# Paged attention on Trainium2: the page table held on chip and bounded by VectorE, both page numbers of a pair read by one register load

## The diff under test

The whole page table, 8 rows of 64, is loaded once into a tile `table_in` of one partition. DVE clips it with one instruction (minimum with the last page's number, maximum with 0) into `table`. SP, after issuing two small loads, waits for that, and copies the first row from `table` into `row_next` by a DMA from SBUF to SBUF. The rows of each round come from `table` in the same way, with the sequence number as an offset on the source. In `load_pages` the two numbers of a pair, which lie side by side, are read by one call that loads both and leaves out the check at run time; their order is then reversed, as before.

```diff
--- before.py
+++ after.py
@@ -883,6 +883,7 @@
         ident = keep["ident"]
         NX, NW = 4, 4
         row_last, row, row_next = (m.sb(n, [1, NPG], I32) for n in ("row_last", "row", "row_next"))
+        table, table_in = m.sb("table", [1, NS, NPG], I32), m.sb("table_in", [1, NS, NPG], I32)
         qf, kf = m.sb("qf", [P, 2, CH]), m.sb("kf", [P, 2, CH])
 
         qhh, qlb, khl, kh1 = (m.sb(n, [P, T], F32R) for n in ("qhh", "qlb", "khl", "kh1"))
@@ -913,6 +914,7 @@
         Q_B, S_B = 6, 7
 
         row_loaded, waited = m.sem("row_loaded"), m.sem("waited")
+        table_loaded, table_ready = m.sem("table_loaded"), m.sem("table_ready")
         loaded, consts, wide_set = m.sem("loaded3"), m.sem("consts3"), m.sem("wide_set")
         bias_now_ready = m.sem("bias_now_ready")
         bias_rounded, bias_cut, bias_ready, b_filled = (m.sem(n) for n in ("bias_rounded", "bias_cut", "bias_ready", "b_filled"))
@@ -931,6 +933,7 @@
         own_ready, col_ready, col_copied, att_stored = (m.sem(n) for n in ("own_ready", "col_ready", "col_copied", "att_stored"))
 
         cache = {x: A[x][0].rearrange("g s h d -> g s (h d)") for x in ("cache_k", "cache_v")}
+        NPAGES = min(cache[x].shape[0] for x in cache)
         LAGS = 5
         K_END = NKK
         VG = 2 * PP
@@ -958,9 +961,11 @@
 
             @block.sync
             def _(sp):
-                sp.dma_start(row_next[:], A["page_table"][0:1, :]).then_inc(row_loaded, 16)
+                sp.dma_start(table_in[:], A["page_table"][:, :].rearrange("(o b) r -> o b r", o=1)).then_inc(table_loaded, 16)
                 sp.dma_start(bias_all[:], A["sb_bias"].to_broadcast([P, H])).then_inc(loaded, 16)
                 sp.dma_start(qsT[:], A["qT"].rearrange("(j p) n -> p j n", p=P)[:, :, T:NT]).then_inc(loaded, 16)
+                sp.wait_ge(table_ready, 1)
+                sp.dma_start(row_next[:], table[:, 0, :]).then_inc(row_loaded, 16)
                 sp.wait_ge(row_loaded, 16)
 
                 def load_qk(b, c):
@@ -984,8 +989,11 @@
 
                 def load_pages(which, ring, sem, row, n, free):
 
-                    at = [NPG - 1 - (n * PP + k) for k in range(PP)]
-                    pages = [sp.value_load(row[0:1, r:r + 1], min_val=0, max_val=cache[which].shape[0] - 1) for r in at]
+                    low = NPG - (n + 1) * PP
+                    _, ids = nc.values_load_multi_w_load_instructions(
+                        row[0:1, low:low + PP], engines=[mybir.EngineType.SP], min_val=0, max_val=NPAGES - 1,
+                        skip_runtime_bounds_check_because="DVE has put every id of the table between 0 and the last page")
+                    pages = ids[::-1]
                     if free is not None:
                         sp.wait_ge(*free)
                     for k, page in enumerate(pages):
@@ -1007,7 +1015,7 @@
                 def round_(b, first, last):
                     tables = [(row, b)] + [(row_last, b - 1)] * (not first) + [(row_next, b + 1)] * (not last)
                     for place, seq in tables:
-                        sp.dma_start(place[:], A["page_table"][bass.ds(seq, 1), :]).then_inc(row_loaded, 16)
+                        sp.dma_start(place[:], table[:, bass.ds(seq, 1), :].rearrange("o b r -> o (b r)")).then_inc(row_loaded, 16)
 
                     sp.wait_ge(row_loaded, 48 if first else b * 48 + (32 if last else 48))
                     sp.nop().then_inc(waited, 1)
@@ -1161,6 +1169,8 @@
             @block.vector
             def _(dve):
                 tt, ts, stt = dve.tensor_tensor, dve.tensor_scalar, dve.scalar_tensor_tensor
+                dve.wait_ge(table_loaded, 16)
+                ts(table[:], table_in[:], NPAGES - 1, 0, ALU.min, ALU.max).then_inc(table_ready, 1)
                 dve.wait_ge(loaded, 32)
                 dve.wait_ge(consts, 9)
                 for g in range(VG):
```

## The computation

```python
page_table = jax.random.permutation(ks[7], n_phys)[:n_used].reshape(DEC_BATCH, n_pages).astype(jnp.int32)
...
k_past = cache_k[l][page_table].reshape(bs, n_past, N_ATT_HEADS, HEAD_DIM)
v_past = cache_v[l][page_table].reshape(bs, n_past, N_ATT_HEADS, HEAD_DIM)
...
    z = jnp.einsum('bqhd,bkhd->bhqk', q.astype(jnp.float32), k.astype(jnp.float32)) * (HEAD_DIM ** -0.5)
    z = z + bias.astype(jnp.float32)[None, :, None, None]
    mask = k_pos[None, :] < q_pos[:, None]
    log_keep = jnp.where(mask, jax.nn.log_sigmoid(-z), 0.0)
    later = lax.cumsum(log_keep, axis=3, reverse=True) - log_keep
    w = jnp.where(mask, jnp.exp(jax.nn.log_sigmoid(z) + later), 0.0)
    return jnp.einsum('bhqk,bkhd->bqhd', w, v.astype(jnp.float32)).astype(v.dtype)
```

## The kernel as it stood

| | |
|---|---|
| time, median of 3 runs | 4127.91 us (4125.93 to 4132.65) |
| the profiled execution: its own time | 4125.38 us |
| its span, first to last instruction | 4123.6 us |
| the attention stage in the span | about 734 to 2083 us |
| a round of it (first product of round 1 to that of round 7, a sixth) | 164.6 us |
| mean granted clock of PE | 0.921 of full speed |
| busy over the whole span | PE 86%, DVE 50%, ACT 34%, POOL 12% |
| page transfers, K and V | 512 + 512 of 256 KB |

### One profiled run, no edit

One profiled execution on the slowest core, in us unless ns is written; L12 is line 12 of the kernel. 1 busy time (PEld: TensorE's weight loads), 2 busy tenths in 40 slices (PEclk: granted clock), 3 DMA queues, 4 the chain that ended last, 5 costly groups with the idle time before them and its releaser, 6 DMA issues. The chain is left out here.

```text
span 4123.6 us, 53257 instructions
## 1 busy us (share of the span) xinstructions
PE 3545.7 (86%) x15061; PEld 2388.0 (58%) x15061; DVE 2044.7 (50%) x2887; ACT 1400.5 (34%) x2197; POOL 482.4 (12%) x704
## 2 busy tenths in 40 slices
PE   4999838688878878888669969998999899999996
PEld 4888724333333333333248847787778778777782
DVE  5111078786767757667344545533552454344421
ACT  4110111464544544535223324423442343222210
POOL 1000010232322323323101100000000000000000
PEclk8999957898999989989879989999999999999999
DMA  3111261667667676677644543333333333322224
GB/s 112 67 66 51 69 64 31 190 198 231 216 218 233 218 227 219 218 233 231 204 169 143 148 116 88 94 130 112 92 102 112 112 92 120 121 76 71 82 86 152
DMA packets 484811, 568.10 MB, mean 138 GB/s; under 512 B 64069, under 2 KB 305829, under 8 KB 482517
## 3 DMA queue, kind: packets, MB, share of 16 engines
q1 hardware_dynamic: 477898, 540.70, 43.4%
q10 hardware_dynamic: 6608, 25.25, 1.6%
q0 software_dynamic: 144, 0.52, 0.1%
HBM read 505.97 MB, written 59.30 MB: 137 GB/s over the span
## 5 line engine op out<-in xcount | busy, mean ns | idle before, releaser
L1952 PE MATMUL ffn_bank<-ffn_xh,ffn_wh 128*128 128x512 f32 x1408 | 564.7, 401 | 52.6 <-DVE ffn_wl L2095 33.4
L1952 PE MATMUL ffn_bank<-ffn_xh,ffn_wl 128*128 128x512 f32 x1408 | 559.6, 397 | 0.0
L1952 PE MATMUL ffn_bank<-ffn_xl,ffn_wh 128*128 128x512 f32 x1408 | 556.5, 395 | 0.0
L1243 DVE TENSOR_TENSOR att_prod<-att_Kr,att_bank 128x1024 f32<-128x1024 f32 x256 | 311.3, 1216 | 158.8 <-DMA att_Kr<-in_cache_k_dram 157.3
L1331 PE MATMUL att_bank<-att_X,att_negtri 128*128 128x512 f32 (+3 forms) x640 | 318.9, 582 | 50.2 <-POOL att_X L1077 27.2
L1952 PEld LDWEIGHTS ffn_bank<-ffn_xh,ffn_wh 128*128 128x128 f32 x1408 | 265.9, 189 | 125.7 <-DVE ffn_wl L2095 46.4
L1090 POOL TENSOR_TENSOR att_S<-att_S,att_X 128x512 f32<-128x512 f32 (+3 forms) x256 | 277.1, 1083 | 441.9 <-PE att_bank L1339 292.9
L1248 DVE TENSOR_REDUCE att_z_s<-att_prod 128x16 f32<-128x1024 f32 x256 | 313.0, 1223 | 8.8
L1126 ACT ACTIVATE att_X<-att_bank 128x512 f32<-128x512 f32 (+2 forms) x320 | 170.6, 533 | 421.8 <-PE att_bank L1321 419.2
L1291 PE MATMUL att_bank<-att_Vr,att_w_s 128*8 128x512 f32 x1024 | 161.8, 708 | 168.6 <-DMA att_Vr<-in_cache_v_dram 168.5
L1952 PEld LDWEIGHTS ffn_bank<-ffn_xh,ffn_wl 128*128 128x128 f32 x1408 | 266.1, 189 | 63.9
(11 more groups left out here) (343 smaller groups left out, 6029.7 us busy)
## 6 DMA issues: line engine op xcount, KB each, us to landing
att_Kr<-in_cache_k_dram SPq DMA_DIRECT2D x512, 256.0 KB, 2.7
att_Vr<-in_cache_v_dram SPq DMA_DIRECT2D x512, 256.0 KB, 2.7
ffn_wdf<-in_w_down_dram SPq DMA_DIRECT2D x110, 512.0 KB, 3.4
ffn_stage<-in_w_gate_dram SPq DMA_DIRECT2D x88, 512.0 KB, 3.9
ffn_stage<-in_w_up_dram SPq DMA_DIRECT2D x88, 512.0 KB, 3.9
ffn_stage<-xnT_dram SPq DMA_DIRECT2D x32, 260.0 KB, 3.4
qku_work<-in_x_prompt_dram SPq DMA_DIRECT2D x16, 512.0 KB, 5.2
att_qf<-qT_dram SPq DMA_DIRECT2D x64, 128.0 KB, 3.2
```

The costliest lines, as they stand in the source:

```text
L1243: tt(pr, Kr[:, kk % KSLOTS], bank[:, Q_B, :][:, None, :].to_broadcast([P, PP, AW]), ALU.mult).then_inc(k_used, 1)
L1952: mm = pe.matmul(bank[:, first + s, :], w[:, j, k, :], x[:, k, 0:CH], start=(k == 0 and n == 0), stop=(k == KD - 1 and n == 2))
```

## Forecast, written ahead of the run

SP's instruction stream was taken as the bound, 164.8 us a round. Gains of 162.6 (rounds 1 to 6), 15.2 (round 7), 13.3 (last V pairs) and 2 us (start) sum to 193: 3935 us as a median, range 3906 to 4010.

## Timing with the edit

Change in run time: -4.5%.

The changed kernel takes 3941.17 us, median of 4 runs (3936.55 to 3949.59), against 4127.87 us before; ratio 0.9548, 95% interval 0.953 to 0.9567. The forecast was 3935 us in a range of 3906 to 4010.

The account below looks back on a forecast made before the run.

Parts of the forecast that it names:

- SP as the bound: Attention rounds before the change: SP's instruction stream sets the pace, 164.8 us a round, 2.215 us a page pair.
- PE as the next bound: Rounds after the change: PE sets the pace at 3.39 us a step, 137.5 us a round, gaining 162.6 us over rounds 1 to 6.
- The product phase: From a round's first product to its last: 31 intervals of 3.39 us, 105.1 us; round 2 took 135.7 before.
- the rest of a round: From a round's last product to the next round's first: 32.4 us, taken from round 2, with nothing waiting for pages.
- The price of the new load: SP's one load of two page numbers: 0.31 us with its gap, upper bound 0.62, so a pair costs 1.41 us (1.72).
- The tail: Last 24 V pairs after the last round: 1.66 us a pair at 317 GB/s instead of 2.24, gain 13.3 us.
- rival B: DMA engines become the bound in the rounds, at 250 GB/s sustained: 4010 us; chance 0.20.
- The start: Stage start: the table's new waits make the first transfers 4.8 us later; net gain 2 us, bounds -5 to +5.
- C's first form: SP's page numbers: two loads stay, arithmetic and check go; 0.50 us a pair gained, SP's round 133 us; no separate chance.
- A: Forecast case for the rounds: PE sets the pace, 3935 us, own range 3906 to 3970; chance 0.72.
- C's second form: SP's page numbers: two loads and arithmetic stay, only the check goes; SP's round 157 us, 4071 us; chance 0.04.
- D: Slower: SP's two-register load takes a slow path, 1.42 us, adding 0.30 us a pair; 4276 us; chance 0.02.

Follow-up runs that it names:

- two loads, no check: The changed kernel, but with a separate unchecked register load for each page number: 3950.06 us, ratio 0.9559 to the kernel before.
- one load, with its check: The changed kernel with both registers in one load, but run-time arithmetic and assert back for each number: 4098.75 us, ratio 0.993 to the kernel before.
- the six nops: The changed kernel with six semaphore nops added on SP in every pair: 4020.41 us, ratio 0.9743 to the kernel before.

## Review

### Why the prediction was right

**SP as the bound, and its time for page numbers as the gain: shown.** The loads alone give the whole gain, the table alone gives none, and putting back the checks (0.55 us a pair) gives most of it back.

**PE as the next bound, at about 137.5 us a round: shown in the rounds.** Mean rounds are 137 to 140 us in all seven profiles of kernels with a pair of 1.70 us or less and unchanged PE work. Taking all reading of numbers away shortens no round, and PE work that was nearly free before lengthens every round after.

The number 137.5 is nearer than its two parts, and that much is luck. The product phase takes 107.3 us in the mean, not 105.1, and the rest of a round 31.1, not 32.4. I had said of that rest in round 2 that nothing waits for pages in it; the trace before has a wait of PE for a V page of 2.6 us there (1176 to 1208 us), and in the changed kernel, without this wait, the same stretch takes 29.5. Nor are the 105.1 us a sum of equal steps: of PE's 39 step intervals in round 2 only 16 are the 3.36 to 3.39 us of a full-width step, the others 1.7 to 5.3. That light and heavy steps cancel came out in the sum; it was assumed, not worked out.

The spread of 136 to 141 us between rounds goes with the granted clock: 0.98 in round 2, 0.94 in round 5 [the windows above]. In round 5 the granted clock fell to 0.50 of full at 1510.5 us for 3.4 us and at 1551.4 us for 6.9 us, right behind waits of PE for POOL's masks of 1.6 and 1.9 us; the other two drops that touch a round, at its two ends, follow waits of 2.6 us for the sample's query, and round 2 has only these.

**The price of the new load: inside the bounds, wrong in the value taken.** I took 0.31 us a load with its gap, it is 0.51, between the two bounds of 0.31 and 0.62. So a pair costs 1.60 us and not 1.41, and SP's round is 136.3 - 11.6 = 125 us and not 113, which is why its waits are 11.6 us a round and not tens. It cost nothing in the rounds, since that slack took it. The second register adds 0.20 us to the 0.27 of the first (472 and 269 ns).

**The tail: right in size, wrong in mechanism.** I put 1.66 us a pair on the DMA engines at 317 GB/s. It is 1.59, and it is SP's (1.10 for the transfers plus 0.51 for the load): with two loads it is 1.68, with none 1.30, and only then are the DMA engines full, at 380 GB/s. The two errors, load too cheap and DMA engines too slow, met at nearly the same number, and that is luck.

**DMA engines (rival B): fell.** I gave it 0.20 and bounded the rate by the 259 GB/s seen in a round. The changed kernel moves 316 GB/s in 28 us without one wait of PE. A rate seen while the issuing engine is the limit says nothing of what the DMA engines can do. Their busy share carried forward, 0.70 at 223 to 317 GB/s, was nearer and still too low: with no numbers to read they moved 380 GB/s over 28 us in the tail. The nearest row for that was the 386 GB/s over 10 us of the earlier trace rows, which I had and passed over.

**The start: as forecast, small.** The first q transfer goes 3.9 us after the stage's first issue (before 1.2), the first page 10.1 us after it (before 8.1). That is 2.8 and 2.1 us later, where I had put 4.8: I took 2.5 us for each landing from the pages, while the table is there for DVE 1.3 us after its issue began (742.30 to 743.58). Round 0 took this back, net 0.7 us.

**C's first form**, two loads without arithmetic and check, is "two loads, no check": 3950 us, and A holds, as said. **C's second form (0.04)**, arithmetic that stays, has a near kin in "one load, with its check": 4099 us and a mean round of 160 us. The trace of the changed kernel has no such arithmetic.

**The slower one (D, 0.02)** fell with the 472 ns: it needed a load of over 1.12 us, and SP's loads from SBUF take 269 ns for one register and 472 for two.

### What to carry to other kernels

An engine that counts as idle can set the pace: read the issuing queue's own waits and the spacing of its issues, and where it has neither a wait nor a gap, count its instructions: here each cost SP its duration and some 0.04 us between. Before taking work off it, find the next engine in a stretch where the first isn't felt yet, for its pace there is what the change can give, and what lies beyond is worth nothing. And take the DMA engines' room from a row in which they are full: neither the highest rate under another bound (259 GB/s) nor their busy share carried forward (317) gave it here (380).

### What was not expected of the hardware

**DVE's clip of the table is slow for its size.** 512 int32 numbers in one partition take 0.86 us, more than I had allowed (0.7):

```profile
743.58 0.86 DVE L1173 TENSOR_SCALAR att_table<-att_table_in 1x512 int32<-1x512 int32 x1 [6.94 <-DMA att_table_in<-in_page_table_dram]
```

**Rows out of SBUF cost SP more to issue.** In the median a 256-byte row took 0.23 to 0.30 us to issue out of DRAM (L1010 in the profile before) and takes 0.52 to 0.62 out of the table; the slowest kind:

```profile
L1018 SPq DMA_DIRECT2D att_row<-att_table x8: 591/624/2461, 766.7 to 1711.5; - x8
```

The trace counts more packets for them: from 884.0 to 890.9 us two such rows are 64 packets of queue q1, and two rows out of DRAM in the kernel before are 4 (876.1 to 883.2 us). Over the whole execution q1 has 478590 packets where it had 477898, 692 more: 30 for each of the 23 rows, and 2 for the table. Whether the packets are why these rows are slower to issue wasn't tried.

**Runs of one kernel differ by the stage ahead of the change.** The attention stage began at 725.7 to 748.5 us in these profiles, with identical code before it. The windows view of 620 to 725 us, in the state-space stage, for the changed kernel, for "two loads" and for the six nops:

```profile
620.00:725.00 105.00, 97.74 (x296) 48.74 (x297) 87.03 (x260) 11.91 (x30) 0.00 (x0) 0.70 0.15 31
```

```profile
620.00:725.00 105.00, 100.95 (x286) 49.84 (x286) 82.15 (x243) 11.12 (x28) 0.00 (x0) 0.63 0.15 31
```

```profile
620.00:725.00 105.00, 94.65 (x322) 47.35 (x320) 83.80 (x242) 12.31 (x31) 0.00 (x0) 0.76 0.21 42
```

Granted clocks of 0.70, 0.63 and 0.76 there go with stage starts at 742.3, 748.5 and 725.7 us: the same code at another mean granted clock (over all that precedes the stage, 0.83, 0.82 and 0.85). What follows the stage differs by 3 us at most. So this would account for most of a spread of 13 to 36 us between the times of one changed kernel, though only one run of each was profiled, and it is the reason to compare kernels that differ by under 0.5% by their stages. What decides the clock in that stage was not looked into.
